# Four layer norms whose statistics start inside the last weight item

**Profiler page.** One profiled execution on the slowest core, in us unless ns is written; L12 is line 12 of the kernel. 1 busy time (PEld: TensorE's weight loads), 2 busy tenths in 40 slices (PEclk: granted clock), 3 DMA queues, 4 the chain that ended last, 5 costly groups with the idle time before them and its releaser, 6 DMA issues.

```text
span 2693.9 us, 38016 instructions
## 1 busy us (share of the span) xinstructions
PE 2529.3 (94%) x15246; PEld 2025.2 (75%) x15246; DVE 1366.7 (51%) x2011; ACT 1046.8 (39%) x1422; POOL 82.0 (3%) x72
## 2 busy tenths in 40 slices
PE   7999999998999998899989999989987999999993
PEld 6888888776788886776768888677765787888872
DVE  4433435565442444466343323256653666666666
ACT  4222234344321223345342222234543556555552
POOL 1000010001000000000000000000000000000000
PEclk9999999999999999999999999999998899999997
DMA  4222232101232231311113222122103577777773
GB/s 146 101 102 78 108 110 95 55 32 55 94 109 94 94 109 51 106 74 48 63 52 107 107 79 105 67 90 94 48 32 147 202 274 263 274 271 267 270 263 138
DMA packets 50751, 328.29 MB, mean 122 GB/s; under 512 B 5856, under 2 KB 5984, under 8 KB 19168
## 3 DMA queue, kind: packets, MB, share of 16 engines
q1 hardware_dynamic: 45184, 310.60, 32.1%
q0 software_dynamic: 4032, 13.88, 1.4%
q10 hardware_dynamic: 1440, 2.50, 0.3%
HBM read 317.51 MB, written 9.44 MB: 121 GB/s over the span
## 4 chain that ended last, share of the span: by engine, by line
PE 86%; DVE 6%; ACT 4%; DMA 2%; issue 2%; POOL 1%; ACTq 0%; DVEq 0%; SPq 0%; POOLq 0%
PE ps L2264 16%; PE ps L2266 16%; PE ps L2265 16%; PE ps L921 5%; PE ps L1527 3%; PE ps L1513 3%; PE ps L1528 3%; PE ps L1529 3%; PE ps L1570 2%; PE ps L1556 1%; PE ps L426 1%; PE ps L1572 1%; PE ps L1571 1%; PE ps L976 1%; PE ps L1011 1%
## 5 line engine op out<-in xcount | busy, mean ns | idle before, releaser
L2264 PE MATMUL ps<-xh,wh 128*128 128x512 f32 x1344 | 533.8, 397 | 37.6 <-DVE xl L2123 13.3
L2265 PE MATMUL ps<-xl,wh 128*128 128x512 f32 x1344 | 530.6, 395 | 0.0
L2266 PE MATMUL ps<-xh,wl 128*128 128x512 f32 x1344 | 529.8, 394 | 0.0
L1896 DVE TENSOR_TENSOR wl<-raw,wh 128x2048 fp32r<-128x2048 f32 (+3 forms) x137 | 326.2, 2381 | 153.0 <-ACT wh L1891 153.0
L1891 ACT CAST wh<-raw 128x2048 fp32r<-128x2048 f32 (+3 forms) x137 | 270.1, 1972 | 326.8 <-PE ps L2266 291.3
L1745 DVE TENSOR_TENSOR wml<-raw_m,wmh 128x2048 fp32r<-128x2048 f32 (+1 forms) x146 | 307.0, 2115 | 118.3 <-ACT wmh L1605 117.6
L2264 PEld LDWEIGHTS ps<-xh,wh 128*128 128x128 f32 x1344 | 256.8, 191 | 96.6 <-issue 22.7
L1605 ACT CAST wmh<-raw_m 128x2048 fp32r<-128x2048 f32 (+1 forms) x146 | 257.6, 1770 | 106.4 <-PE ps L1513 72.6
L2265 PEld LDWEIGHTS ps<-xl,wh 128*128 128x128 f32 x1344 | 256.7, 191 | 54.4 <-issue 1.0
L2266 PEld LDWEIGHTS ps<-xh,wl 128*128 128x128 f32 x1344 | 256.7, 191 | 54.4
L2266 PE MATMUL ps<-ah,wl 128*128 128x512 f32 x528 | 205.6, 389 | 0.0
(11 more groups left out here) (364 smaller groups left out, 3862.0 us busy)
## 6 DMA issues: line engine op xcount, KB each, us to landing
raw_m<-in_moe SPq DMA_DIRECT2D x104, 1024.0 KB, 5.1
raw<-in_ffn_up SPq DMA_DIRECT2D x65, 1024.0 KB, 4.8
raw_m<-in_moe SPq DMA_DIRECT2D x32, 768.0 KB, 4.2
raw<-in_in SPq DMA_DIRECT2D x20, 1024.0 KB, 4.8
raw<-in_ffn_down SPq DMA_DIRECT2D x12, 1536.0 KB, 6.4
raw<-in_ffn_down SPq DMA_DIRECT2D x12, 1280.0 KB, 5.3
raw<-in_cmp SPq DMA_DIRECT2D x8, 1024.0 KB, 4.8
raw<-in_out SPq DMA_DIRECT2D x8, 1024.0 KB, 4.8
```

Source lines behind the costliest of these rows:

```text
L1896: nc.vector.tensor_tensor(wl[:, slot, 0:size], raw[:, slot, 0:size], wh[:, slot, 0:size].bitcast(F32), ALU.subtract).then_inc(lo_ready, 1)
L2264: nc.tensor.matmul(dst, hi_w, hi_x, start=(k == 0), stop=False)
L2265: nc.tensor.matmul(dst, hi_w, lo_x, start=False, stop=False)
L2266: return nc.tensor.matmul(dst, lo_w, hi_x, start=False, stop=(k == last_k))
```

**Starting point.**

- median of three runs: 2700.65 us (2699.31 to 2701.22)
- the profiled execution: 2695.72 us
- its span, first to last instruction: 2693.9 us
- PE busy: 2529.3 us, 94%
- DVE busy: 1366.7 us, 51%
- ACT busy: 1046.8 us, 39%
- POOL busy: 82.0 us, 3%
- PE's mean granted clock: 0.975

**Computes.**

```python
h = layer_norm(x, ln_in_g, ln_in_b)
for l in range(2):
    m = hybrid_mixer(h, w_in[l], ...)
    h = layer_norm(ALPHA * h + m, ln1_g[l], ln1_b[l])
    f = swiglu(h, ...) if l == 0 else moe_swiglu(h, ...)   # 8 experts, top 2
    h = layer_norm(ALPHA * h + f, ln2_g[l], ln2_b[l])

def layer_norm(x, g, b):
    mu = mean(x); var = mean(square(x - mu))
    return (x - mu) * rsqrt(var + 1e-5) * g + b
```

**Change tried.** For each of the four norms:

- POOL adds up chunks 0 to 5 of `xT` as their adds are done (`norm_sums`), and PE turns the sum into a mean in one matmul between m = 0 and m = 1 of the last item (`norm_middle`).
- DVE shifts all eight chunks by the mean of the six (`norm_shift`), before the last add. In the `out` projections chunks 6 and 7 are shifted by it over ALPHA, since the last add multiplies them by ALPHA.
- ACT squares the shifted chunks 0 to 5 while PE works on m = 1, and chunks 6 and 7 behind the last add. POOL adds up the squares of chunks 0 to 3. All squares have tiles of their own.
- Behind the last item PE adds chunks 6 and 7 to what is left of the mean (chunks 0 to 5 sum to nothing now), adds the squares, and takes off the square of that rest with a matrix of -1/1024 (`LESS_D`), a new constant (`norm_end`). DVE subtracts the rest from the eight chunks in one more pass.
- Bias and cast become one ACT operation into `xh`; DVE makes `xl` as `(xT + b) - xh`. The bias on `xT` itself is added by POOL (`norm_bias`), as each chunk's `x_lo` is done (`ln1_0`), or behind the mixer's tables (`ln_in`, `ln2_0`). The next add to `xT` waits for it (`n_bias`).
- `mtab` is loaded from the first item of `out2` on, not behind the norm.

Loops over the items of these projections are written out where one item differs. Switches for shorter programs (`stop`) go; they were not used.

The functions `norm_sums` and `norm_bias` are POOL's, `norm_stats` is ACT's, `norm_shift`, `norm` and `low` are DVE's, `norm_middle` and `norm_end` PE's:

```diff
         def pool_moe(pool):
-            pool.wait_ge(n_bias, KD)
-            pool.dma_start(mtab[:], t["mtab"]).then_inc(tables3, 16)
...
+            def norm_sums(name, n):
+                i = LN[name]
+                for c in range(6):
+                    pool.wait_ge(evac_done, n - 2 + c // 2)
+                    if c == 0:
+                        ins = nc.gpsimd.tensor_copy(part_sum[:], xT[:, 0])
+                    else:
+                        pool.wait_ge(n_sum, LN_SUMS * i + c)
+                        ins = nc.gpsimd.tensor_tensor(part_sum[:], part_sum[:], xT[:, c], ALU.add)
+                    ins.then_inc(n_sum, 1)
+                for c in range(4):
+                    pool.wait_ge(n_sq, LN_SQUARES * i + c + 1)
...
+                        ins = nc.gpsimd.tensor_tensor(part_square, part_square, squares_of[c], ALU.add)
+                    ins.then_inc(n_sum, 1)
+
+            def norm_bias(name):
+                for c in range(KD):
+                    pool.wait_ge(x_lo, split_base[name] + c + 1)
+                    nc.gpsimd.tensor_scalar(xT[:, c], xT[:, c], vec(LN_AFFINE[name][1])[:, c:c + 1], None, ALU.add).then_inc(n_bias, 1)
...
+            for l, name in enumerate(("ln_in", "ln2_0")):
+                norm_sums(name, first[f"ffn{l + 2}_down1"] + 3)
+                pool.wait_ge(x_lo, split_base[name] + KD)
+                mixer_tables(l)
+                norm_bias(name)
+                if l:
+                    pool.wait_ge(evac_done, first["out2"] + 1)
+                    pool.dma_start(mtab[:], t["mtab"]).then_inc(tables3, 16)
+                norm_sums(f"ln1_{l}", first[f"out{l + 1}"] + 3)
+                if l == 0:
+                    norm_bias("ln1_0")
+            pool_moe(pool)
...
+            def norm_stats(name, n):
+                i = LN[name]
+                act.preload_act_table_set(LN_EXP)
+                for c in range(KD):
+                    if c < 6:
+                        act.wait_ge(n_ctr, 2 * KD * i + c + 1)
+                    else:
+                        act.wait_ge(evac_done, n + 1)
+                    nc.scalar.activation(squares_of[c], xT[:, c], ACT.Square).then_inc(n_sq, 1)
+                act.wait_ge(n_mean, 2 * i + 2)
+                nc.scalar.activation(mean_square, ps[:, 3], ACT.Square, scale=float(KD) ** 0.5).then_inc(n_sq, 1)
+                act.wait_ge(n_stat, i + 1)
...
-                    chain.then(nc.scalar.activation(xT[:, k], xT[:, k], ACT.Identity, bias=vec(b)[:, k:k + 1]))
-                    nc.scalar.copy(xh[:, k], xT[:, k]).then_inc(x_hi, 1)
+                        nc.scalar.activation(xh[:, k], xT[:, k], ACT.Identity, bias=b[:, k:k + 1]).then_inc(x_hi, 1)
...
+            def norm_shift(name, old):
+                i = LN[name]
+                dve.wait_ge(n_mean, 2 * i + 1)
+                for c in range(KD):
+                    by = -float(KD) / 6.0 / (1.0 if c < 6 else old)
+                    nc.vector.scalar_tensor_tensor(xT[:, c], ps[:, 2], by, xT[:, c], ALU.mult, ALU.add).then_inc(n_ctr, 1)
+                dve.wait_ge(n_ctr, 2 * KD * i + KD)
+
+            def norm(name, n):
+                i, (g, b) = LN[name], LN_AFFINE[name]
+                dve.wait_ge(evac_done, n + 1)
+                dve.wait_ge(n_mean, 2 * i + 2)
+                dve.wait_ge(n_sq, LN_SQUARES * (i + 1))
+                for k in range(KD):
+                    nc.vector.tensor_tensor(xT[:, k], xT[:, k], ps[:, 3], ALU.subtract).then_inc(n_ctr, 1)
+                dve.wait_ge(n_ctr, 2 * KD * (i + 1))
                 dve.wait_ge(n_rstd, i + 1)
                 def low(k):
-                    nc.vector.tensor_tensor(xl[:, k], xT[:, k], xh[:, k].bitcast(F32), ALU.subtract).then_inc(x_lo, 1)
+                    nc.vector.scalar_tensor_tensor(xl[:, k], xT[:, k], vec(b)[:, k:k + 1], xh[:, k].bitcast(F32), ALU.add,
+                                                   ALU.subtract).then_inc(x_lo, 1)
...
+            def norm_middle(name):
+                pe.wait_ge(n_sum, LN_SUMS * LN[name] + 6)
+                nc.tensor.matmul(ps[:, 2], consts[:, ONES_D:ONES_D + P], part_sum[:], start=True, stop=True).then_inc(n_mean, 1)
+
+            def norm_end(name, n):
...
+                square(4)
+                square(5)
+                pe.wait_ge(evac_done, n + 1)
+                nc.tensor.matmul(ps[:, 3], ones, xT[:, 6], start=True, stop=False)
+                nc.tensor.matmul(ps[:, 3], ones, xT[:, 7], start=False, stop=True).then_inc(n_mean, 1)
+                pe.wait_ge(n_sum, LN_SUMS * (i + 1))
+                nc.tensor.matmul(ps[:, 6], ones, part_square, start=False, stop=False)
+                square(6)
+                square(7)
+                pe.wait_ge(n_sq, LN_SQUARES * (i + 1))
+                nc.tensor.matmul(ps[:, 6], consts[:, LESS_D:LESS_D + P], mean_square, start=False, stop=True).then_inc(n_stat, 1)
```

More of the change, by code:

```diff
@@ L91, with stream_plan @@
 VCOL, NVEC = vector_columns()
-def stream_plan(stop):
+def stream_plan():
     sizes, first = [], {}
@@ L114, in stream_plan, with build @@
     ffn("ffn2")
[L115 to L125, removed]
+    for l in (1, 2):
+        stage(f"in{l}", [ITEM] * 4)
+        stage(f"tok{l}", [KD * 280])
+        stage(f"cmp{l}", [ITEM] * 4)
+        stage(f"conv{l}", [ITEM] * 6)
+        stage(f"out{l}", [ITEM] * 4)
+        if l == 1:
+            ffn("ffn3")
     return sizes, first
-def build(nc, t, out, stop="all"):
-    sizes, first = stream_plan(stop)
-    full = stop == "all"
+def build(nc, t, out):
+    sizes, first = stream_plan()
     with ExitStack() as ctx:
@@ L1875, in _ @@
                     load_ffn("ffn3")
[L1876 to L1883, removed]
+            sp_moe(sp)
         def act_split(n, slot, half, size):
@@ L2002, in ffn @@
+            def ffn(name, ups, after=None, norm=None):
                 for part, count in enumerate(FF_PARTS):
@@ L2078, in _ @@
                 rms_hi("ffn2", c)
-            ffn("ffn2", FF)
-            def post_norm(name, done):
-                act.wait_ge(evac_done, done)
-                norm_stats(name)
-                norm_hi(name, split_base.get(name))
-            if stop == "block1":
-                return
-            post_norm("ln_in", first["in1"])
-            act_mixer(act, chain, 0)
-            plain_items("out1", 4)
-            post_norm("ln1_0", first["ffn3_up0"])
-            ffn("ffn3", 2 * FF)
-            post_norm("ln2_0", first.get("in2", len(sizes)))
-            if full:
-                act_mixer(act, chain, 1)
-                plain_items("out2", 4)
-                post_norm("ln1_1", len(sizes))
-                act_moe(act, chain)
+            ffn("ffn2", FF, norm="ln_in")
+            act_mixer(act, chain, 0)
+            out_items(1, "ln1_0")
+            ffn("ffn3", 2 * FF, norm="ln2_0")
+            act_mixer(act, chain, 1)
+            out_items(2, "ln1_1")
+            act_moe(act, chain)
         @block.vector
@@ L2176, in down @@
                                 rms_lo(after, c)
-                    if part and after:
+                    if part:
                         for j in range(4):
@@ L2239, in _ @@
                 rms_lo("ffn2", c)
[L2240 to L2258 removed]
+            ffn("ffn2", FF, 1.0, 0.5, norm_name="ln_in")
+            dve_mixer(dve, chain, 0)
+            out_items(1, "ln1_0")
+            ffn("ffn3", 2 * FF, ALPHA, 1.0, norm_name="ln2_0")
+            dve_mixer(dve, chain, 1)
+            out_items(2, "ln1_1")
+            dve_moe(dve, chain)
         @block.tensor
@@ L2334, in step @@
                     mm.then_inc(item_done, 1)
-                item_loop(pe, first[f"out{l}"], 4, step, peel_first=True)
+                    if j == 3:
+                        norm_end(norm, n)
+                for j in range(4):
+                    n = first[f"out{l}"] + j
+                    step(n, n % 2, n // 2, j)
             def tokens(n, width):
@@ L2352, in tokens, with ffn @@
                 mm.then_inc(item_done, 1)
-            def ffn(name, split, ups):
+            def ffn(name, split, ups, norm=None):
                 for part, count in enumerate(FF_PARTS):
@@ L2369, in _ @@
             pe_block1_mixer(pe)
-            ffn("ffn2", "ffn2", FF)
-            def post_norm(name, done):
-                pe.wait_ge(evac_done, done)
-                norm(name)
-            if stop == "block1":
-                return
-            post_norm("ln_in", first["in1"])
+            ffn("ffn2", "ffn2", FF, "ln_in")
             columns("in1", 4, KD, xh, xl, x_lo, split_base["ln_in"])
```

193 lines of the change are left out of this document (84 added, 109 removed).

**After the run.** Change in run time: -1.7%.

The changed kernel takes 2653.17 us (median of four, 2649.5 to 2655.43), the kernel before 2699.98 (2696.06 to 2701.22): ratio 0.9834, 95% interval 0.9819 to 0.985, so 46.8 us less. The forecast was 2661, range 2653 to 2673; the median lies 0.2 above the lower end of the range. The profiled execution took 2649.5 us, 46.2 less than that of before, where the sum gave 39.7.

The account below looks back on a forecast made before the run. PE holds 86% of the chain, so its waits behind the four norms' last adds bound the kernel. Gains of 9.4 + 6.8 + 9.4 + 14.1 = 39.7 from 2695.72 give 2656.0; the median lies 4.9 above: 2661 us, range 2653 to 2673.

Parts of the forecast that it names:

- the sum: Gains at `ln_in`, `ln1_0`, `ln2_0` and `ln1_1`: 9.4 + 6.8 + 9.4 + 14.1 = 39.7 us.
- The norm's head: From last add to first matmul and last `xl` at `ln_in`: matmul at 12.65 (before 21.56), `xl` ends 21.35 (before 31.08).
- POOL beside the mixer: At `ln_in` and `ln2_0`, POOL's bias beside item 1's split and the mixer's windows costs 0.3 us each (0 to 1.3).
- The shift: Eight DVE operations before each norm's last add, 4.9 to 5.4 us, hidden under m = 1; mean's matmul on PE +0.89.
- The rival in which it is held up too: POOL's copy and adds delay DVE's shift, up to 3.5 us per norm; 2672 to 2673 us; chance 0.15.
- `ln1_0`: Gain 6.8 us, after prices of 0.8 for POOL's late sum and 2.8 for its bias delaying DVE (7 x 0.4).
- `ln1_1`: Logits' copy starts 17.9 us behind the last add, before 32.0, without waiting for `mtab`; gain 14.1.
- The Trainium skill's rule: DVE instructions with two SBUF inputs and POOL's SBUF reads exclude each other; each bias would cost the copy's whole 0.64 us.
- Nothing contends: Rival: POOL and DVE never delay each other; gain 43 us, 2657.5, down to 2653 if the clock stays up; chance 0.09.
- The clock gives it back: Rival: PE's first item runs slowly throughout, 6 us lost at each of three norms; gain 21, 2679 us; chance 0.08.
- No change: Rival: the waits only move behind the norm, to weights or tables; chance 0.03.
- Slower: Rival: PE waits mid-item for POOL's sum; adds over 10 us later would give 2705 us or more; chance 0.03.

Follow-up runs that it names:

- bias behind: The changed kernel with POOL's bias at `ln1_0` held until the last `xl`; measured 2651.57 us (ratio 0.9817 to the kernel before).

**Why the forecast held, point by point.**

*The norm's head* is right. The first matmul at `ln_in` stands 12.41 behind where the add began before (1025.09 + 13.59), forecast 12.65. The subtractions come right behind ACT's square, the products right behind the subtractions, with Ln and Exp in their cover. The last `xl` ends 21.1 behind that point, forecast 21.35.

*POOL beside the mixer* was priced at 0.3 each. The splits and `win` stay at 2.29 and 1.19, so the price was nothing; with the head's 0.25 this is why `ln_in` and `ln2_0` gave 0.6 more than forecast. It is one of the terms that were mis-sized.

*The shift* on DVE cost nothing: 4.88 for eight beside POOL's copy and adds, all of it done ahead of the last add. The rival in which it is held up too falls. Its matmul on PE cost 0.97, forecast 0.89.

*`ln1_0`* is mis-sized. PE's wait for POOL's sum was 0.44 (forecast 0.8). Five products paid about 0.43 and the last `xl` 0.23 (I had seven products at 0.4). The split ended 3.13 behind the last `xl` (3.41). The price of one hold-up was right, their number was not: three products had started when the first bias began at 1348.09, then each of five biases met one product, the sixth met the last `xl`, and the last two met the split, which lost next to nothing (2.31). One bias took 1.56 us at least and 1.95 in the mean (15.62 for eight). I had put a copy's 0.64 for it, and made it 0.4 in the proportion in which the add of the earlier trace rows was felt (1.03 of 1.56). In that proportion the real bias would have cost 1.03 each. So that the 0.4 came out is luck.

*`ln1_1`*: the copy starts 17.24 behind the same point, forecast 17.9. It starts 1.14 behind the last bias, where I had taken 1.5 for the last chunk. Profiles whose edits lie elsewhere show up to 1.55 there (bias behind), so the 0.4 is within what the site scatters.

*The Trainium skill's rule* ("SBUF — State Buffer", section "Who interferes with whom") is borne out in what contends (two SBUF tensors: product, split 2.75, `xl`) and in what does not (the shift, the product with `rstd` in PSUM). Its price is that of an exclusive lock: the later one waits for the other. Where DVE's split ran first this fits: POOL's two adds took 1.9 us longer. Where POOL's bias ran first it does not. Beside the product at 1350.92, which is shown above, ran this bias:

```profile
1350.65 1.78 POOL L1943 TENSOR_SCALAR xT<-xT,vecs 128x512 f32<-128x512 f32 x1
```

The product lost 0.43 and ended at 1352.10, the bias at 1352.43. So it did not wait for the end of the bias.

*Nothing contends* falls with the products of 1.18, though the time came out nearer to its 2653 to 2657.5. *The clock gives it back* falls: PE's first item behind `ln1_0` took 13.2 us where 13.7 stood. *No change* falls with the table of sites. *Slower* has its mechanism, as the late sum shows, but POOL is 0.7 to 1.3 us early or 0.44 late, not 10.

*The sum* was 42.8 by site against 39.7, with the surplus in terms that were priced too high and in 0.7 of clock at `ln1_0`. The rest of 46.3 lies outside the sites; 1.3 of it, in the window shown, is the clock's. So the mechanism held, but that the median stayed inside the range, at its lower end, is in part luck. Why equal stretches are granted different clocks was not tried and stays open.

**What to carry to other kernels.**

Statistics of a norm that follows a matrix product in pieces can start on idle engines inside the last piece; what is left behind it is one short chain, and it is worth asking of each step whether it has to stand on PE's path (here a matmul in the middle, 1 us at each norm, for numerical safety alone). A small table loaded at the last moment costs its wait, and half as much again once it falls into the traffic of the next weights (6.3 and 9.7 us). Compare by site, from an event ahead of the edit to the one that waits behind it. Sites that end at DVE repeat closely (35.72 to 35.73 at `ln_in` in three profiles whose edits lie elsewhere), those that hang on PE's own work to 0.4 to 0.7, while the total wanders by several.

**What the runs showed of the hardware.**

- POOL's TENSOR_SCALAR with a column of scalars on 128x512 takes 1.56 us at the least, where a copy takes 0.61 and an add 1.29 (as at `ln1_1`, with no split of DVE beside it).
- POOL's hold on DVE was paid per meeting, and here not in full: 0.43 for a product, 0.22 for an `xl` whose neighbours read PSUM, 0.45 for a split of 2.29. The other way it was dearer: POOL's two adds took 4.6 us beside that split and 2.7 without.
- The same 63 matmuls took 14.3, 15.9 or 17.2 us at mean granted clocks of 1.00, 0.89 and 0.82. The first two figures are of two profiles with the same code up to there.
- A load of a table of 397 KB took 3.4 us from issue to landing with nothing else moving (116 GB/s), and 6.9 amid the experts' weights (352 GB/s).
